# One inference step of a hybrid decoder trunk: last delta pair's masked levels on VectorE, keys and values stored after the sampled states have landed, first output weights asked for ahead of the residual

**Profile.** One profiled execution on the slowest core, in us unless ns is written; L12 is line 12 of the kernel. 1 busy time (PEld: TensorE's weight loads), 2 busy tenths in 40 slices (PEclk: granted clock), 3 DMA queues, 4 the chain that ended last, 5 costly groups with the idle time before them and its releaser, 6 DMA issues.

```text
span 1616.0 us, 36184 instructions
## 1 busy us (share of the span) xinstructions
PE 1544.8 (96%) x14680; PEld 1498.1 (93%) x14680; DVE 932.9 (58%) x1123; ACT 644.8 (40%) x752; POOL 192.2 (12%) x293
## 2 busy tenths in 40 slices
PE   7999999999989779999999999999999999999996
PEld 6998999999879679998799999999999999999995
DVE  4444646557744335675487666666666644445566
ACT  5344343343413434454454333444333333333344
POOL 0000202021698501000100000000011000000000
PEclk9999999999999999999999999999999999999998
DMA  8688878786788967545655455555776555555553
GB/s 303 222 332 334 293 280 338 288 315 223 225 239 249 307 235 299 176 168 177 250 194 180 162 180 179 183 182 181 261 260 230 216 200 178 178 184 175 170 179 113
DMA packets 104340, 365.18 MB, mean 226 GB/s; under 512 B 14385, under 2 KB 48378, under 8 KB 77210
## 3 DMA queue, kind: packets, MB, share of 16 engines
q1 hardware_dynamic: 89682, 322.66, 57.2%
q0 software_dynamic: 12752, 39.73, 7.1%
q10 hardware_dynamic: 1792, 1.20, 0.4%
HBM read 353.27 MB, written 10.47 MB: 225 GB/s over the span
## 4 chain that ended last, share of the span: by engine, by line
PE 74%; SPq 6%; DVE 5%; issue 5%; ACT 4%; DMA 4%; POOL 1%; POOLq 0%; ACTq 0%; DVEq 0%
PE psum_g L519 21%; PE psum_g L520 20%; PE psum_g L521 20%; PE M L2118 3%; SPq L604 3%; PE M L2133 3%; DVE wl L503 2%; ACT wh L498 2%; SPq L671 1%; DMA raw<-w_out_t 1%; PE psum_g L2427 1%; DMA raw<-w_in_t 1%; PE M L519 1%; PE M L520 1%; PE M L521 1%
## 5 line engine op out<-in xcount | busy, mean ns | idle before, releaser
L519 PE MATMUL psum_g<-xh,wh 128*128 128x264 f32 (+1 forms) x2414 | 708.9, 294 | 25.4 <-DVE wl L503 10.9
L503 DVE TENSOR_TENSOR wl<-raw,wh 128x2048 fp32r<-128x2048 f32 (+1 forms) x223 | 502.7, 2254 | 328.2 <-ACT wh L498 327.7
L520 PE MATMUL psum_g<-xl,wh 128*128 128x264 f32 (+1 forms) x2414 | 688.6, 285 | 0.0
L521 PE MATMUL psum_g<-xh,wl 128*128 128x264 f32 (+1 forms) x2414 | 688.0, 285 | 0.0
L498 ACT CAST wh<-raw 128x2048 fp32r<-128x2048 f32 (+1 forms) x223 | 418.3, 1876 | 264.5 <-PE psum_g L521 203.9
L519 PEld LDWEIGHTS psum_g<-xh,wh 128*128 128x128 f32 x2414 | 458.5, 190 | 41.5 <-issue 25.8
L520 PEld LDWEIGHTS psum_g<-xl,wh 128*128 128x128 f32 x2414 | 458.9, 190 | 3.1 <-issue 2.9
L521 PEld LDWEIGHTS psum_g<-xh,wl 128*128 128x128 f32 x2414 | 456.8, 189 | 0.0
L519 PE MATMUL psum_g<-gh,wh 128*128 128x264 f32 x704 | 200.4, 285 | 0.4 <-DVE wl L503 0.4
L520 PE MATMUL psum_g<-gl,wh 128*128 128x264 f32 x704 | 199.4, 283 | 0.0
L521 PE MATMUL psum_g<-gh,wl 128*128 128x264 f32 x704 | 199.4, 283 | 0.0
(11 more groups left out here) (430 smaller groups left out, 1682.2 us busy)
## 6 DMA issues: line engine op xcount, KB each, us to landing
raw<-w_t SPq DMA_DIRECT2D x88, 1024.0 KB, 4.8
raw<-w_in_t SPq DMA_DIRECT2D x55, 1024.0 KB, 7.5
kring<-cache_k_t SPq DMA_DIRECT2D x96, 512.0 KB, 4.5
sraw<-cache_k_t SPq DMA_DIRECT2D x32, 512.0 KB, 6.2
raw<-w_out_t SPq DMA_DIRECT2D x16, 1024.0 KB, 5.0
raw<-w2a_t SPq DMA_DIRECT2D x16, 1024.0 KB, 4.8
raw<-w2b_t SPq DMA_DIRECT2D x16, 1024.0 KB, 4.8
raw<-w2c_t SPq DMA_DIRECT2D x16, 768.0 KB, 4.3
```

Of the source, the lines that this page charges most:

```text
L503: eng.tensor_tensor(wl[:, u % 2, 0:nk], raw[:, u % 2, 0:nk], wh[:, u % 2, 0:nk].bitcast(F32), ALU.subtract).then_inc(raw_used, 1)
L519: nc.tensor.matmul(out, hi_w, x_hi(k), start=(k == order[0]), stop=False)
L520: nc.tensor.matmul(out, hi_w, x_lo(k), start=False, stop=False)
L521: last = nc.tensor.matmul(out, lo_w, x_hi(k), start=False, stop=(k == order[-1]))
```

**Old kernel.**

- median of 3 runs: 1614.0 us (1613.58 to 1620.36)
- profiled execution: 1618.0 us, of which the profile's span is 1616.0 us
- PE busy: 1544.8 us, 96% of the span
- ends of units 35, 43, 47 (ACT takes their result): 430.6, 557.7, 605.9 us

**Reference program.**

```python
proj = x @ w_in_l                                   # 2048 x 7184
# group A, prompt: gated delta rule, 8 heads x 128, in chunks
L   = where(tri_strict, (k*beta) @ k.T * decay, 0)  # per chunk and head
sol = triangular_solve(L, rhs, unit_diagonal=True)
...
# group A, sampled tokens: one step per token on its own state (8 x 8 heads x 128 x 128)
S = S * exp(g); u = beta * (v - S.T k); S = S + k u; o = S.T q
...
# group B, sampled tokens: block-sparse attention, top 3 of 8 past blocks of a paged cache, then own block
# outputs of both groups -> w_out, then x <- LayerNorm(ALPHA * x + f(x))
```

**Patch.**

- The masked levels of pair 3 leave POOL's program. DVE makes them: level 0 right after `at0`, level l+1 right after the two instructions of level l (`t1`, `yi` or `xi`). The semaphore `b_pool` is renamed `b_mask`; what PE waits for is the same. Pairs 0 to 2 stay on POOL.
- POOL stores `kv`, `edge` and `conv_kept` only when all 16 state loads have landed, no longer when group 14 is used.
- SP asks for the weights of unit 48 before it waits for `e_out` and loads `xf`, no longer behind them.

```diff
             ahead(47)
+            ahead(48)
             sp.wait_ge(e_out, E_OUT)
             wait(sp, w_dve, "rows")
             wait(sp, e_dve, "pv")
             sp.dma_start(xf[:], a["x_t"]).then_inc(d_resid, 16)
-            ahead(48)
             ahead(49)
...
             values(0)
             values(1)
-            level(3, 0)
             wait(pool, e_dve, f"c{BLOCKS - 1}")
             values(2, (2,))
             wait(pool, e_pe, "pown")
             values(2, (3,))
-            level(3, 1)
-            values(3)
-            for group in range(4, 9):
-                values(group)
-                level(3, group - 2)
-            for group in range(9, 16):
+            for group in range(3, 16):
                 values(group)
             store_state(3)
             pool.wait_ge(v_used, 14)
             nc.gpsimd.memset(zk, 0.0).then_inc(e_pool.sem, 1)
-            pool.wait_ge(v_used, 15)
+            for s in range(2):
+                pool.wait_ge(d_state[s], 16 * 8)
...
+                def level(l):
+                    if p == 3:
+                        wait(dve, b_pe, f"t1_{l - 1}", p) if l else wait(dve, b_dve, "at0", p)
+                        mask = C[:, _C["levels"][0] + l * P:_C["levels"][0] + (l + 1) * P]
+                        nc.vector.tensor_tensor(cm, at0, over(mask), ALU.mult).then_inc(b_mask.sem, 1)
...
                     vec(nc.vector.tensor_tensor(at0, bank4(B_), dec, ALU.mult))
+                    level(0)
...
                             vec(nc.vector.tensor_tensor(xi, over(ident), t1, ALU.subtract))
+                        if l + 1 < LEVELS:
+                            level(l + 1)
```

More of the change, by code:

```diff
@@ L387, in build @@
                       [f"t1_{LEVELS - 1}", f"y_{LEVELS - 1}", "y_end", "sdec", "sf", "ow"])
-        b_pool = steps("b_pool", ["tg"] + [f"cm{l}" for l in lv])
+        b_mask = steps("b_mask", ["tg"] + [f"cm{l}" for l in lv])
         e_pe = steps("e_pe", ["own", "pt", "pown"])
@@ L775, in decays @@
                 nc.gpsimd.tensor_tensor(tg, over(const("tri")), g_hc[:, 2 * p:2 * p + 2].rearrange("p h c -> p (h c)")
-                                        .unsqueeze(2).to_broadcast([P, 4, P]), ALU.mult).then_inc(b_pool.sem, 1)
+                                        .unsqueeze(2).to_broadcast([P, 4, P]), ALU.mult).then_inc(b_mask.sem, 1)
             def level(p, l):
@@ L780, in level @@
                 mask = C[:, _C["levels"][0] + l * P:_C["levels"][0] + (l + 1) * P]
-                nc.gpsimd.tensor_tensor(cm, at0, over(mask), ALU.mult).then_inc(b_pool.sem, 1)
+                nc.gpsimd.tensor_tensor(cm, at0, over(mask), ALU.mult).then_inc(b_mask.sem, 1)
             def store_state(p):
@@ L2142, in delta @@
                 if s == 0:
-                    wait(pe, b_pool, "tg", p)
+                    wait(pe, b_mask, "tg", p)
                     nc.tensor.matmul(M[:, A_], ones, flat4(tg), start=True, stop=True).then_inc(b_pe.sem, 1)
@@ L2163, in delta @@
                     if not xy and l == 0:
-                        wait(pe, b_pool, "cm0", p)
+                        wait(pe, b_mask, "cm0", p)
                         wait(pe, b_dve, "vb", p)
@@ L2169, in delta @@
                     elif not xy:
-                        wait(pe, b_pool, f"cm{l}", p)
+                        wait(pe, b_mask, f"cm{l}", p)
                         wait(pe, b_dve, f"x_{l - 1}", p)
```

**Forecast.** The prediction took SP's queue to bound the kernel between 430 and 620 us, with PE waiting at its end. Its terms, -4.3 - 5.8 - 2.9 = -13.0 us, took the median 1614.0 to 1601.0 us, range 1594 to 1608.

**Outcome.** Faster: a run takes 0.72% less time than it did.

The changed kernel takes 1603.95 us (median of 6 executions, 1600.86 to 1607.11), the kernel before 1615.0 us in the same set (6, 1612.47 to 1620.36): ratio 0.9928, 95% interval 0.9915 to 0.9942, a gain of 11 us. The profiled execution took 1602.35 us, its span is 1600.4. The forecast was 1601.0, and 13.0 us of gain.

What follows compares the result with a forecast made beforehand.

Steps and rivals of the forecast that it cites:

- SP's queue is the bound: Between 430 and 620 us SP's issuing of cache and state loads sets the pace, and PE waits at its end.
- Term A: Masked levels moved to DVE: SP's gap ahead of cache group 6 shrinks, gaining 4.3 us, bounds 0 and 5.2.
- PE gets 4.3: PE could be 6.7 us earlier from group 3 on, but gains only 4.3 and waits for the cache for the rest.
- Cover of 2.2 us: Waiting left ahead of the first states, of 8.05 us before; it would absorb lateness from the levels on DVE.
- The old order repeats 10.1 us earlier: After the first states land, last states, unit 46's weights and `u_scratch` follow in the same order, 10.1 us earlier.
- Term B: Stores moved behind the states: the states no longer share the DMA engines with them, gaining 5.8 us, bounds 5.2 and 6.8.
- the 11 that I had named as a sign of being wrong: If the eight first states still took over 11 us to land, the gain from moving the stores would be wrong.
- Stores at 0: The moved stores, issued from 566.8 us and ending near 575, were costed at 0 us.
- Term C: Unit 48's weights ahead of the residual: ACT's cast of them starts earlier, gaining 2.9 us, bounds 0 and 3.4.
- The wait ahead of unit 48: Sign of being right: PE's 3.44 us wait there would be under 1 us.
- I count nothing: A shorter wait for the states gives back some time run at 1.2 GHz; this was counted as no gain.
- The sum: Whole kernel: -4.3 - 5.8 - 2.9 = -13.0 us, giving 1601.0 us; chance of the forecast 0.60.

Runs made afterwards that it cites:

- e10: The changed kernel itself, run again for a second profile; ratio to the kernel before 0.9929.
- e11: Changed kernel plus unit 47's weights asked for first, ACT's table load later, last pair's state store three groups earlier on POOL; 1601.5 us, ratio to before 0.9906.
- e2: Kernel before with only the stores of kv, edge and conv_kept moved behind all state loads; ratio to before 0.9985.
- e9: Changed kernel with the store of kv cut to 8 of its 128 partitions; ratio to the kernel before 0.9929.
- e8: The kernel before, unchanged, run once more for a second profile; stretch 195.05 us against 196.40 in the first.
- e4: Changed kernel with unit 47's weights asked for right behind unit 46's; ratio to the kernel before 0.9921.
- e7: Changed kernel with POOL issuing 10 of its 12 cache loads a group from group 3 on; ratio to the kernel before 0.9914.

**Why the prediction was right, and where not.**

- **Bound.** "In this stretch SP's queue is the bound" is the step that failed, by half. POOL's queue was as long: it issued its last cache load 129.1 us after the mark, SP at 129.0. My own rows had it: 12 loads in 7.04 us and 0.91 us for page numbers are 7.95 us a group on POOL, 16 times.
- **Term A, -4.3.** The size holds (3.9 in the stretch, 4.5 and 2.8 by the times), and SP begins the states 4.8 us earlier (means 124.6 and 129.4). But "PE gets 4.3" is wrong: TensorE came to the first states 138.3 us after the mark before (mean of 565.70 - 8.05 - 419.26 and 562.46 - 7.94 - 416.39) and comes there at 138.8 now. All of the mask's 6.7 us went into waits for the last groups of the cache. Taking seven levels out of POOL's queue did not shorten it. The level at 457.55 stood in the time in which the next page numbers are read: 1.27 us with a level, 0.91 without. POOL was 1.1 us ahead of before at its ninth group (63.4 us after the mark against 64.5), and level with it again behind an idle time of 2.12 us amid its tenth (76.5 against 76.7). Between 430 and 550 us POOL's idle time grew from 10.1 to 18.0 us.
- **Cover of 2.2 us.** Those waits used it up. That cost 10.1 - 7.4 = 2.7 us at this place (state products at 138.8 after the mark, before 146.2), and most of it came back in the next step, which hangs on SP's queue.
- **"The old order repeats 10.1 us earlier"** nearly held for what SP's queue carries: the last states land 147.0 us after the mark instead of 156.8, 9.8 us earlier, and the r1 product, which needs unit 46's weights, follows at 155.3 instead of 164.5, 9.2 earlier. One wait in SP's queue I did not name: SP waits for the end of the store of the last pair's state, 1.5 us in the first profile and 3.7 in e10. e11 shows it to be worth little (0.8 us), with the DMA engines full.
- **Term B, -5.8.** 5.4 in the stretch alone, 4.2 to 4.9 out of the changed kernel: a little too large. The eight first states take 12.2 us in the changed kernel (12.5 in e10), over the 11 that I had named as a sign of being wrong. SP now begins them while POOL still issues its last cache loads, and in e2, where it begins them 1.3 us behind POOL's last load, they take 10.6; that this makes the difference is not shown. The round robin of the Trainium skill (DMA: Bandwidth & Descriptors, Queues, rings and completion order), read as even shares of the bytes, would have made term B 2.7; 17.3 us against 10.6 for eight states does not fit that reading.
- **Stores at 0.** Within 0.5 us (e9). SP never waited for `e_out`.
- **Term C, -2.9.** 2.8 in the changed kernel, 3.0 alone; the cast is where I had it. The wait ahead of unit 48 was a poor sign: under 1 us in the first profile, 2.22 in e10, with the same gain.
- **The clock, "I count nothing".** The first 64 state products took 3.27 us at a granted clock of 0.72 (3.62 in e8); they take 1.94 us now that no wait stands ahead of them. These 1.3 to 1.7 us I left out, and they hide part of what the cover cost. The window over them, 555 to 567 us, which answers to the earlier trace rows:

```profile
555.00:567.00 12.00, 11.63 (x205) 11.00 (x194) 3.30 (x4) 4.17 (x8) 1.63 (x3) 1.00 1.06 325
```

- **The sum.** -13.0 forecast, -11.6 in the stretch. By the means of two profiles each, the changed kernel is 8.8 us ahead at unit 47's first product and 11.6 at unit 48's and 49's: A and B brought 8.8 of 10.1, C 2.8 of 2.9. The three runs of one part add up to 12.3, so 0.7 of the miss are sizes and 0.7 that the parts overlap; neither is larger than the 1.35 us between two profiles of one kernel.

**What to carry to other kernels.**

Where two queues fill one buffer, read both to their last issue before pricing the shortening of one: the other is the next bound, and it may be there already. An operation taken off an engine brings that engine nothing if it stood in a time in which the engine waits anyway; look at what gap will stand in its place. What is lost at one wait can come back at the next, when that hangs on another queue, so follow the sum to the place where the order of before returns.

**What was unexpected of the hardware.**

- The time of the same 64 state products grows with the wait ahead of them, roughly: 1.94 us behind no wait and behind 2.16 us, 3.04 behind 3.60, 3.48 behind 5.08, 3.27 and 3.62 behind 8.05 and 7.94 (e8). A long wait costs its own time and up to 1.7 us more in what follows (full speed is 2.4 GHz; the 0.50 in e4 is 1.2 GHz). In e4 waits of 1.60 and 1.92 us stood ahead of the fall; behind 0.37 and 1.68 us the same unit ran at 1.00. Such a loss can shorten the next wait and so stay out of the time, as in unit 47.
- POOL shows an idle time of about 2 us amid the loads of one and the same group in both kernels (1.87 us at 495.93 before, 2.12 at 492.48 after) that no wait of the program explains. It stands ahead of POOL's 114th cache load in every run; in e7, with 10 loads a group, that load is in the next group (2.29 us at 498.77). So it hangs on the count of loads, not on the group; its cause is open.
